# Six ring slots for U rows and six for V rows in place of five and seven, and another buffer for the last unit of projections

### What is the reference?

```python
def peer(xblocks, w_q, sub_keys_1, sub_keys_2, expert_u, expert_v):
    def block(xb):
        q = (xb @ w_q).reshape(TB, PEER_HEADS, PEER_KEY_DIM)
        s1 = jnp.einsum('thd,nd->thn', q[..., :PEER_HALF], sub_keys_1)
        s2 = jnp.einsum('thd,nd->thn', q[..., PEER_HALF:], sub_keys_2)
        t1, i1 = lax.top_k(s1, PEER_TOPK)
        t2, i2 = lax.top_k(s2, PEER_TOPK)
...
        top, sel = lax.top_k(cand, PEER_TOPK)
        idx = jnp.take_along_axis(cidx, sel, axis=-1)
        g = jax.nn.softmax(top.astype(jnp.float32), axis=-1).astype(xb.dtype)
        u = jnp.take(expert_u, idx, axis=0)
        a = jax.nn.gelu(jnp.einsum('thkd,td->thk', u, xb), approximate=False)
        ve = jnp.take(expert_v, idx, axis=0)
        return jnp.einsum('thk,thkd->td', g * a, ve)
    return lax.map(block, xblocks)
```

### What was edited?

The ring keeps its twelve tiles; six of them are U slots and six V slots. The projection buffers 6 to 9 stay in the last two tiles of the ring, which are now V slots 4 and 5. The last unit (the eighteenth) goes to buffer 4, half of the tile `part`, which the sixteenth unit also uses, in place of buffer 6. The fetches into the last two U slots wait in the first round until the weights that lay there have been used.

```diff
-NU = 5
-NV = 7
+NU = 6
+NV = 6
...
-UNIT_PO = [n % 6 for n in range(BEHIND)] + [4, 5, 6, 7, 8, 9, 4, 5, 6]
+UNIT_PO = [n % 6 for n in range(BEHIND)] + [4, 5, 6, 7, 8, 9, 4, 5, 4]
...
-        po += [a[:, h * 512:h * 512 + 512] for a in (part, ring[:, NU + 5, :], ring[:, NU + 6, :]) for h in range(2)]
+        po += [a[:, h * 512:h * 512 + 512] for a in (part, ring[:, NU + 4, :], ring[:, NU + 5, :]) for h in range(2)]
...
                 if n >= NU:
                     pool.wait_ge(u_free, n - NU + 1)
-                elif n == NU - 1:
+                elif n >= NU - 2:
                     pool.wait_ge(query_ready, 3)
```

### Where does the old version spend its time?

The page is one execution under the profiler, slowest core; times in us unless marked ns, Lnnn a source line. Parts: engine busy times, 40 slices in busy tenths (PEclk is TensorE's granted clock), DMA queues, the critical chain, the costliest instruction groups (busy, mean ns, idle before and its releaser), DMA issues.

```text
span 3202.0 us, 33928 instructions
## 1 busy us (share of the span) xinstructions
PE 2462.6 (77%) x11043; PEld 995.8 (31%) x11043; DVE 2121.8 (66%) x5235; ACT 550.8 (17%) x1025; POOL 1993.8 (62%) x2128
## 2 busy tenths in 40 slices
PE   8996796778668899867866886678766786676566
PEld 4563352225224433223511341233322251121111
DVE  1257767876776466557577777876677776776763
ACT  2211121211121111112112111221122111111001
POOL 0025667767765466546577676776677676767775
PEclk9998897888888899978978898878888896878778
DMA  6379999999999999999899999999999999999998
GB/s 240 128 245 410 369 372 409 407 375 399 409 381 403 345 407 403 380 399 353 309 409 409 378 406 408 408 389 380 407 409 409 365 409 398 393 391 387 410 409 317
DMA packets 350134, 1203.32 MB, mean 376 GB/s; under 512 B 37696, under 2 KB 54344, under 8 KB 347912
## 3 DMA queue, kind: packets, MB, share of 16 engines
q0 software_dynamic: 304128, 1107.43, 88.2%
q1 hardware_dynamic: 45832, 93.74, 7.9%
HBM read 1186.98 MB, written 14.15 MB: 375 GB/s over the span
## 4 chain that ended last, share of the span: by engine, by line
PE 34%; DMA 28%; POOL 15%; DVE 11%; issue 8%; DVEq 3%; SPq 1%; ACT 0%; another core or an unknown queue 0%; ACTq 0%; POOLq 0%
DMA ring<-in_peer_u_dram,idx 17%; PE acc L1624 11%; DMA ring<-in_peer_v_dram,idx 10%; POOL ring L566 8%; POOL ring L555 7%; PE mx L1511 6%; DVE ring L1228 5%; PE mx L1493 3%; PE mx L1331 3%; PE h2p L1565 2%; PE acc L1315 2%; DVEq L1123 1%; PE acc L1302 1%; PE acc L1576 1%; PE mx L1450 1%
## 5 line engine op out<-in xcount | busy, mean ns | idle before, releaser
L1624 PE MATMUL acc<-ring,wk 128*32 128x512 f32 x4224 | 1275.2, 737 | 652.1 <-DMA ring<-in_peer_v_dram,idx 518.3
L1228 DVE SCALAR_TENSOR_TENSOR ring<-ring,h2p 128x1024 f32<-128x1024 f32 x1056 | 1283.1, 1216 | 614.1 <-DMA ring<-in_peer_u_dram,idx 514.2
L555 POOL DMA_INDIRECT ring<-in_peer_u_dram,idx x1056 | 998.1, 945 | 703.9 <-DVE ring L1228 273.4
L566 POOL DMA_INDIRECT ring<-in_peer_v_dram,idx x1056 | 993.5, 941 | 485.6 <-issue 277.6
L1624 PEld LDWEIGHTS acc<-ring,wk 128*32 128x32 f32 x4224 | 255.5, 124 | 1477.3 <-issue 1284.6
L1511 PEld LDWEIGHTS mx<-reg,weights 128*128 128x128 f32 x1792 | 208.4, 195 | 56.8 <-issue 56.8
L1511 PE MATMUL mx<-reg,weights 128*128 128x128 f32 x1792 | 220.0, 281 | 1.7 <-DVEq L1102 1.7
L783 ACT ACTIVATE gl<-dots 128x16 f32<-128x16 f32 x66 | 14.2, 216 | 907.6 <-DVEq L1231 907.5
L1493 PE MATMUL mx<-weights,reg 128*128 128x512 f32 (+1 forms) x256 | 131.0, 667 | 0.0
L1331 PE MATMUL mx<-weights,reg 128*128 128x512 f32 (+1 forms) x288 | 126.7, 583 | 3.1 <-ACTq L609 3.1
L1565 PE MATMUL h2p<-ch,ident 32*32 32x512 f32 x528 | 80.4, 732 | 43.6 <-DVEq L1231 43.6
(11 more groups left out here) (297 smaller groups left out, 2280.6 us busy)
## 6 DMA issues: line engine op xcount, KB each, us to landing
weights<-in_w_in_dram SPq DMA_DIRECT2D x10, 2048.0 KB, 18.6
ring<-in_peer_u_dram,idx POOLq DMA_INDIRECT x1056, 8.9
ring<-in_peer_v_dram,idx POOLq DMA_INDIRECT x1056, 8.9
weights<-in_peer_w_q_dram SPq DMA_DIRECT2D x8, 2048.0 KB, 12.3
weights<-in_w_out_dram SPq DMA_DIRECT2D x2, 4096.0 KB, 19.6
ring<-in_peer_w_q_dram SPq DMA_DIRECT2D x8, 1024.0 KB, 5.7
xt<-in_x_prompt_dram SPq DMA_DIRECT2D x8, 512.0 KB
ring<-in_w_out_dram SPq DMA_DIRECT2D x2, 2048.0 KB, 13.7
```

Of the source, the lines that this page charges most:

```text
L555: pool.indirect_dma_start(ring[:, n % NU, :], None, u_d, bass.IndirectOffsetOnAxis(ap=idx[:, g % 4, k:k + 1], axis=0)).then_inc(u_in[n % N ...
L566: pool.indirect_dma_start(ring[:, NU + n % NV, :], None, v_d, bass.IndirectOffsetOnAxis(ap=idx[:, g % 4, k:k + 1], axis=0)).then_inc(v_in[ ...
L1228: V.scalar_tensor_tensor(ring[:, n % NU, :], ring[:, n % NU, :], 1.0, h2p[:, :], ALU.mult, ALU.mult, accum_out=dots[:, (g + 1) % 2, k:k + ...
L1624: last = T.matmul(acc[j:j + SUB, cols], wk[:, g % 2, i, :], ring[:, NU + (TOPK * g + i) % NV, cols], start=g % 2 == 0 and i < 2, stop=not ...
```

### What were the times without the change?

| | us |
|---|---|
| time, median of 3 runs | 3193.16 (3192.49 to 3195.48) |
| the profiled execution's own time | 3204.47 |
| its span in the trace | 3202.0 |
| busy: TensorE, VectorE, GpSimd, ScalarE | 2462.6, 2121.8, 1993.8, 550.8 |

### Did it help?

Change in run time: +1.5%.

The kernel takes 3245.44 us (median of 8 runs, 3232.92 to 3253.41) against 3195.96 us before (median of 8): ratio 1.0146, 95% interval 1.0126 to 1.0166, so it is about 49 us slower. The profiled execution has a span of 3257.4 us, 55.4 us more than the one before. The busy times of VectorE (2122.2 us) and GpSimd (1994.5 us) and the bytes (1,203.32 MB) hardly moved. TensorE's busy time rose from 2462.6 to 2488.1 us, at a mean granted clock of 0.846 of full speed where it was 0.856. That does not carry the loss: another execution of the changed kernel had a mean of 0.859 and took 3248.38 us, where executions of the kernel before with 0.859 took 3186.21 to 3203.01 us. What changed is waiting.

The account below looks back on a forecast made before the run. Transfers were taken to bound the kernel (1,107 MB at 409 GB/s, 2,708 us). U stops give back 22 us, V stops lose 18, the start gains 3: 7 us faster, 3186 us, 8 times in 10 between 3160 and 3210.

Parts of the forecast that it names:

- the U side has less slack: In GpSimd's fetches from about 200 us on: at a pair every 2.6 us, U slots cover 12.8 us, V slots 17.9.
- The sixth U slot: At GpSimd's waits for U slots: running up to one pair further, fifteen stops give back 1.5 us each, 22 us.
- Twelve V stops: At GpSimd's waits for V slots: the lost V slot makes twelve stops lose 1.5 us each, 18 us.
- the bandwidth drops: Slices from the fourth on below 405 GB/s, down to 309: a different slot split moves only these, about 140 us.
- The start: GpSimd's 19.8 us wait for the last unit's store should halve; with transfers full there, counted as 3 us gained.
- The strongest way to the other side: TensorE frees V rows in pairs: some twenty V stops lose 40 us, U returns 20, about 3,213 us; slower 0.28.

### Why was the prediction wrong?

The prediction was 7 us faster, 3186 us, with a range up to 3210; the kernel became 49 us slower (ratio 1.0146, 1.0126 to 1.0166).

In each step GpSimd fetches one tile of U rows, which VectorE uses, and one of V rows, which TensorE uses; a stop is GpSimd waiting ahead of a fetch for a free slot.

The main cause is the lost V slot. With one V slot taken away and no U slot added the kernel took 3250.3 us (ratio 1.0166), the whole loss. TensorE frees V tiles in pairs; with six V slots GpSimd, which issues U, V, U, V in order, stops at the first V fetch of a pair and no longer at the second (157 waits of over 0.6 us at the first and 1 at the second, where seven slots had 3 and 64; one at the second in each is the wait for the stores at the start). The U fetch that stood between the two is thereby behind the stop, and VectorE runs dry: its waits for U tiles grew by 52.6 us, from 514.2 to 566.8, TensorE's for V tiles by 9.5 us (one such stop of 7.24 us left VectorE idle for 4.91 us ahead of the next U tile). Most of the loss is this U fetch: with the same six and six slots, and both U fetches of a pair issued ahead of its V fetches, the kernel took 3208.2 us (ratio 1.0043); with the second U fetch put behind both V fetches it took 3290.46 us (ratio 1.0304). Both of these orders let the two V fetches leave together, so that alone is not what brought the time back. About 13 us are then left against before. In that order the first V fetch of a pair still stands behind a stop that with seven slots it was ahead of; that the 13 us come from it was not tested.

- *A fetch lands after 8.9 us, five U slots cover 12.8 us and seven V slots 17.9 us, so the U side has less slack.* This is the step that failed. It treats the rings as two independent queues with a slot freed at a time. V tiles come free in pairs, and one engine issues both queues in order, so the V ring also sets how far U may run. GpSimd's longer waits for U slots (273 us against 180) were read as the scarcer side, though they were only the place where one stream happened to stop.
- *The sixth U slot lets GpSimd run a pair further, 22 us.* Wrong: it is hardly used (six U tiles were out after 40 of 1,056 fetches). At six V slots, five U slots took 3250.3 us and six 3245.44 us, within the intervals of each other, and waits for U slots fell to 112.6 us even with five, because GpSimd stopped at V first. Where both U fetches of a pair go out ahead of its V fetches, five U slots do as well as six (3205.11 and 3208.2 us).
- *Twelve V stops lose 1.5 us each, 18 us.* Mis-sized: waits for V slots grew by 251 us, from 180.3 to 431.4. The count was taken from the long stops of the slow slices; the growth came from 157 stops at the first fetch of a pair, where there had been 64 at the second. The fall of the U waits, 196 us, is not a gain to set against it but the same stream standing elsewhere; with the smaller waits the balance is 54.9 us, and the spans differ by 55.4 us.
- *Only the bandwidth drops can be won or lost, about 140 us in all.* No run gained, so as a bound on gains this was not tested. A loss is not bounded by the drops that are there: new ones arose, the mean rate went from 376 to 369 GB/s, and of the 40 slices of the span those at 405 GB/s or more went from sixteen to eight.
- *The start: GpSimd's wait of 19.8 us for a store of projections should halve, worth 3 us.* Right in that it hardly matters: it fell to 6.6 us, and with the last unit's buffer changed alone the kernel took 3196.07 us (ratio 1.0003, 0.9989 to 1.0017).
- *The strongest way to the other side: V rows are freed in pairs, twenty V stops grow by 2 us, 3213 us.* This was the right mechanism with too small a size: it saw the pairs, but neither that every stop comes one fetch earlier, nor that a U fetch goes with it, and it granted 20 us to a U slot that measured about 5, within the noise.

How many fetches are under way can be estimated from their landing time: 2,112 fetches of 8.9 us in a span of 3202.0 us make some six at a time, and of 7.7 us (7.8 for U, 7.6 for V) in 3257.4 us some five. The shortest fetch before took 4.1 us, counted from the start of the 0.94 us that it takes GpSimd; the rest of the median I read as time in the queue, which no run measured by itself. The Trainium skill, page "DMA: Bandwidth & Descriptors", section "Anatomy of one DMA — SWDGE (gpsimd) path", gives about 2.0 us and the bytes at 436 GB/s for one transfer from GpSimd, by which I estimate 3.2 us for 512 KB; the shortest fetch in the trace, 4.1 us, lies somewhat above that.

What stays open: whether a late U fetch costs its time because too few transfers are under way during a stop, or because TensorE, which must wait for VectorE's dot products at the turns between groups, then frees its V tiles later and lengthens the stop. In the slower kernels the two go together (TensorE's waits for the weights and spread rows, which follow from the dot products: 172 us before, 197 us after, 304 us with the U fetch later still). One run speaks against the second by itself: with five and seven slots and both U fetches ahead of the V fetches these waits fell to 138 us and the time did not move (3196.67 us). No run took the two apart.

### What carries over to other kernels?

Where one engine issues two streams in order, as here, a slot is worth what it moves the engine's first stop by, and the stream that a stop is booked under need not be the one that runs short: before trading buffers, ask which fetches stand behind each stop. Where a consumer frees two buffers at a time, look at whether the stop falls on the first or the second fetch of the pair, since here a ring of six and one of seven differed there. Here the order of issue, which costs nothing, was worth nearly as much as a buffer of 512 KB: with eleven tiles, two U fetches ahead of two V fetches took 3205.11 us and alternating fetches 3250.3 us; with twelve, seven of them for V, alternating fetches took 3195.96 us.

### What did the runs show that was not expected?

- One U fetch in each pair of steps moved by one place in GpSimd's order, with the same slots and bytes, moved the time by 37 us one way (3208.2 us) and by 45 us the other (3290.46 us).
- GpSimd's waits for U slots fell by 196 us and the kernel still became 49 us slower, since its waits for V slots grew by 251 us.
- The kernel with six and six slots and the order U, U, V, V spread over 35 us in ten runs (3185.78 to 3221.19 us); its profiled execution had the shortest span of all, 3184.1 us, so that this one execution by itself would have shown a gain that the median does not bear out.
